# A decoder layer on eight cores: the mixer's last stages, the first gate tile, the own rstds, the first sample columns and the last square are reordered

## Chip, cores and metric

One Trainium2 chip, all 8 cores, each with one prompt sequence (2048 tokens) and 16 of the 128 decode sequences. The metric is the device time of the slowest core, in microseconds (us).

## What is computed

One layer, for a prompt and for single decode tokens ("sample"). Cut to what matters:

```python
h = modulate(rms_norm(x, ln_ffn1_pre), sh1, sc1)
x = x + 0.5 * g1 * rms_norm(swiglu(h, w_gate1, w_up1, w_down1), ln_ffn1_post)
h = modulate(rms_norm(x, ln_mix_pre), shm, scm)
u, y, q, f, v, g = split(h @ w_in)
o_lru = rg_lru(causal_conv(u)) * gelu(y)
o_hg  = rms_norm(hgrn2(q, f, v), norm_w) * silu(g)
x = x + gm * rms_norm(concat(o_lru, o_hg) @ w_out, ln_mix_post)
h = modulate(rms_norm(x, ln_ffn2_pre), sh2, sc2)
x = x + 0.5 * g2 * rms_norm(swiglu(h, w_gate2, w_up2, w_down2), ln_ffn2_post)
# swiglu(h, g, u, d) = (silu(h @ g) * (h @ u)) @ d;  shift, scale, gate = silu(c) @ w_ada + b_ada
```

## The kernel before

Width 1024 is 8 chunks of 128 partitions; the prompt is 4 blocks of 512 tokens. Each engine has one written-out instruction stream, and the streams meet by counting semaphores; `wait_ge` stops everything behind it on its engine.

**Two feed-forward layers, four phases.** Phase p = 2*fi + half (fi the layer, half a pair of blocks). In a phase `tensor_ffn` loops over j = 0..21 (columns of 128) and bi = 0, 1 (blocks); n = (p*22 + j)*2 + bi numbers the groups. Each group is a gate product (8 matmuls 128x512, L933) and an up product (8 matmuls, L946). ScalarE takes the silu of the gate (L1161, in p = 0 a plain copy, L1143, for the first three j), VectorE multiplies by up (L1355). The gate of group n waits for the silu of n-2, the up for the product of n-2. Then come the down products (L1010), in the last phase `tensor_tail` (L827, squares summed at L851).

**Weights** go through a ring of ten tiles of 256 KB. `ring_load` on GpSimd's queue (L433) issues a DMA into a slot once the tile that lay there is freed by a PE count; `tensor_ring` is PE's wait for the landing. Before, both waits (gate tile and up tile) stand ahead of the first gate matmul of a j.

**Head.** The first two blocks are squared and summed; `scalar_rstd` makes rstd (Ln L603, Exp L605). `vector_head_xr` (L657) multiplies x by it: 8 chunks of block 0 and 4 of block 1. Then `vector_ada(k, 0)` (L481, L490) makes the coefficient A from the eight w_ada products (L463), and the chunks of h are made by VectorE (`vector_head_h`: block 0's chunks 0-3 at L667, block 1's chunks 4-7 straight from x at L671) and by ScalarE (`scalar_head_h`, L682 and L686: the others). `tensor_head_h` waits chunk by chunk.

**Half ends.** The down outputs' own squares are summed (`tensor_down_sum`, L569) and `scalar_half_end` makes the two blocks' rstds, both right after the silu of the next phase's group j = 0, bi = 0, thus ahead of the silu of bi = 1. ScalarE loads a function table when it changes between silu and Ln/Exp (ACT_TABLE_LOAD).

**Fourth phase, sample columns.** `tensor_sample_gu` (L1059 gate, L1061 up) multiplies the same two tiles by the 16 sample columns. In p = 3 it stands ahead of the gate of bi = 1 in every j; its input hsT is made by `vector_s1` (L1453 to L1457). Block 1's h for this phase is written by `scalar_shift` (L617).

**Mixer.** `tensor_prompt`, `scalar_prompt` and `vector_prompt` run i = 0..18 over 16 units (block, head). For unit n: o (L2109) closes the attention output; ScalarE squares it (`scalar_hsq`, L2392), PE sums (`tensor_hst`, L2046), then Ln (`scalar_rl`, L2400) and Exp. `scalar_ge` (L2287) is gelu of y (y from L1955); `vector_mixl` (L2690) multiplies it with the recurrence. The output products wo(B, dc) (L2024) of the blocks B = 0..2 are spread over i = 6..17, those of block 3 stand last; each is copied out, squared (`scalar_y`, L2250 and L2260, for block 3 `scalar_square_y`) and summed by stw(B, dc) (L1930). `stx` (L1921) sums squares of x made at L2205. `scalar_post_rstd(2)` (L2236) waits for stw(2, 7). `scalar_shift_h` (L2214) and `vector_scale` (L2517) make h of the next phase. Before, at i = 16 hsq(15) stands behind the four shifts, at i = 17 the product mixl(15) behind the four scalings, and stw(2, 7) ahead of wo(3, 0).

**Tail.** `scalar_tail` copies each group out of PSUM (L867), then squares it (L520); `scalar_tail_rstd` (L884, L886) and `vector_tail` (L895, L898) follow.

Of the kernel before, what the change touches and what calls it, by code (L numbers as in the profile page):

```python
# [660 lines left out]
def vector_head_h(k):  # L661

    dve = k.nc.vector
    dve.wait_ge(k.dve_coef, 1)
    dve.wait_ge(k.dve_tmp, 8)
    for c in range(4):
        dve.tensor_scalar(k.hT[0][:, c, :], k.yv[0][:, c, :], k.A[0][:, c, 0:1], None,  # L667
                          ALU.mult).then_inc(k.dve_h, 1)
    for c in range(4, 8):
        k.n_dve.tmp += 1  # L670
        dve.scalar_tensor_tensor(k.hT[1][:, c, :], k.x[:, 1, c, :], k.A[0][:, c, 0:1], k.rstd[1][:], ALU.mult,  # L671
                                 ALU.mult).then_inc(k.dve_tmp, 1)
    k.n_dve.h += 8


def scalar_head_h(k):

    act = k.nc.scalar
    act.wait_ge(k.dve_coef, 1)
    act.wait_ge(k.dve_tmp, 8)  # L680
    for c in range(4, 8):
        act.activation(out=k.hT[0][:, c, :], in_=k.yv[0][:, c, :], func=AF.Copy,  # L682
                       scale=k.A[0][:, c, 0:1]).then_inc(k.act_h, 1)
    act.wait_ge(k.dve_tmp, 12)
    for c in range(4):
        act.activation(out=k.hT[1][:, c, :], in_=k.yv[1][:, c, :], func=AF.Copy,  # L686
                       scale=k.A[0][:, c, 0:1]).then_inc(k.act_h, 1)
    k.n_act.tmp += 16
# [13 lines left out]


RAW = 3
HS = 5
LATE = {3: 0, 5: 1, 7: 2}
SHIFTS = ((0, 1), (2, 3, 4), (5, 6, 7))

# [40 lines left out]
def gpsimd_ffn(k, fi):  # L749
    if fi == 0:  # L750
        for g in range(8, 16):
            gpsimd_ada(k, g)
    for half in range(2):
        p = 2 * fi + half
        for j in range(NJ):
            ring_load(k, ("gate", p, j), k.wg_d[fi][:, j], (k.pe_gate, (p * NJ + j) * 2 + 2))
            ring_load(k, ("up", p, j), k.wu_d[fi][:, j], (k.pe_up, (p * NJ + j) * 2 + 2))
            if p == 0 and j == 12:
                k.nc.gpsimd.dma_start(out=k.kcm[:], in_=k.kc_d).then_inc(k.ld_kc, 16)
                k.nc.gpsimd.dma_start(out=k.wabd[:], in_=k.wabd_d).then_inc(k.ld_wabd, 16)  # L760
                k.nc.gpsimd.dma_start(out=k.wxbd[:], in_=k.wxbd_d).then_inc(k.ld_wxbd, 16)
            for g in sorted(ada_pieces(fi, half, j)[1]):
                gpsimd_ada(k, g)
            if p == 0 and j in LATE:
                k.n_pool.late += 1
                done = (k.pe_sgu, j - RAW + 1 + k.n_pool.late)
                ring_load(k, ("gate again", LATE[j]), k.wg_d[0][:, LATE[j]], done)
                ring_load(k, ("up again", LATE[j]), k.wu_d[0][:, LATE[j]], done)
            if p == 3 and j >= NJ - LAST_B - 2 and j < NJ - 2:
                gpsimd_last(k, j - (NJ - LAST_B - 2))  # L770
        for dc in range(LAST_B if p == 3 else 0, 12 if p == 1 else 8):
            if p == 3:
                for lo, hi in DPARTS:
                    ring_load(k, ("down", p, dc, lo), k.wd_d[fi][:, dc, lo:hi], (k.pe_down, 48 + 2 * dc + 2), hi - lo)
            else:
                gpsimd_down(k, p, dc)
            if p == 2 and dc < 4:
                for d in (2 * dc, 2 * dc + 1):
                    ring_load(k, ("out", d), k.wout_d[:, d], (k.pe_wo, d + 1))
# [76 lines left out]
def scalar_tail(k):  # L856

    act = k.nc.scalar
    for g, (i, first, dcs) in enumerate(tail_groups()):
        n = TAIL[i][2]  # L860
        act.wait_ge(k.pe_down, 48 + g + 1)
        if g == 0:
            act.wait_ge(k.pe_up, 176)
        if first and i >= 2:
            act.wait_ge(k.st_last[i - 2], 16)
        bank = k.pb[5 + g % 2]
        act.activation(out=k.ylast[i][:, dcs[0]:dcs[-1] + 1, :], in_=bank[:, :].rearrange("p (g n) -> p g n", n=n),  # L867
                       func=AF.Copy).then_inc(k.act_y, 1)
        summed = scalar_square(k, bank[:])
        if first and i:  # L870
            scalar_tail_rstd(k, i - 1, summed - 1)
        if g == 6:
            scalar_s2_rs(k, 2, k.pb[2][:, 0:NS])
    scalar_tail_rstd(k, i, summed)
# [27 lines left out]
def tensor_ffn(k, fi):  # L902
# [13 lines left out]
    for half in range(2):  # L916
        p = 2 * fi + half
        for j in range(NJ):
            wg, wu = tensor_ring(k, ("gate", p, j)), tensor_ring(k, ("up", p, j))
            for bi in range(2):  # L920
                n = (p * NJ + j) * 2 + bi
                pg, pu = k.pb[n % 2], k.pb[2 + n % 2]
                if j == 0 and p:
                    tensor_h_ready(k, p, bi)
                if p == 3 and bi == 1:

                    tensor_sample_gu(k, fi, wg, wu)
                if n >= 2:
                    pe.wait_ge(k.act_silu, n - 1)
                for c in range(8):  # L930
                    if j == 0 and p == 0:
                        tensor_head_h(k, bi, c)
                    mm = pe.matmul(pg[:], wg[:, c, :], k.hT[bi][:, c, :], start=(c == 0), stop=(c == 7))  # L933
                mm.then_inc(k.pe_gate, 1)
                if p == 0 and bi == 0 and j >= RAW:
                    tensor_sample_gu(k, fi, wg, wu)
                if n >= 2:
                    pe.wait_ge(k.dve_act, n - 1)
                if j == 0 and bi == 1 and half == 1:

                    pe.wait_ge(k.dve_s2, 5 * fi + 1)
                if j == 0 and bi == 0 and p == 3:

                    pe.wait_ge(k.act_s1, 8)
                for c in range(8):
                    mm = pe.matmul(pu[:], wu[:, c, :], k.hT[bi][:, c, :], start=(c == 0), stop=(c == 7))  # L946
                mm.then_inc(k.pe_up, 1)
                if n == 88:
                    tensor_stw(k, 3, 7)
                if j == 0 and bi == 0 and half == 1:  # L950

                    tensor_down_sum(k, 2 * fi, 1)
                    if fi == 0:
                        tensor_s2(k, 0, k.pb[5][:, 0:NS])
                if p == 1 and j == 12 and bi == 1:
                    tensor_s1(k, 1, k.pb[4][:, 0:NS])
                if p == 2:
                    tensor_sample(k, 2 * j + bi)
                if half == 0 and bi == 0 and j > 1:
                    tensor_ada_pieces(k, fi, half, j)  # L960
# [66 lines left out]
def tensor_h_ready(k, p, bi):  # L1027

    pe, m = k.nc.tensor, k.m
    if p != 2:  # L1030
        pe.wait_ge(k.act_h, (0, 16, 0, 48)[p] + 8 * bi)
        return
    pe.wait_ge(m["sh"], 24 + 8 * bi)
    pe.wait_ge(m["ys"], 31)
    pe.wait_ge(m["yd"], 7)
    pe.wait_ge(m["ge"], NU)
    pe.wait_ge(m["rl"], NU)
# [27 lines left out]
def tensor_head_h(k, bi, c):  # L1065

    pe = k.nc.tensor
    if bi == 0:
        pe.wait_ge(*((k.dve_h, c + 1) if c < 4 else (k.act_h, c - 3)))
    else:  # L1070
        pe.wait_ge(*((k.act_h, c + 5) if c < 4 else (k.dve_tmp, c + 9)))


def tensor_sample_down(k, fi, dc, wd):
# [50 lines left out]
def scalar_ffn(k, fi):  # L1125
# [8 lines left out]
    for half in range(2):  # L1134
        p = 2 * fi + half
        for j in range(NJ):
            for bi in range(2):
# [23 lines left out]
                act.activation(out=k.sg[n % 2][:], in_=k.pb[n % 2][:], func=AF.Silu).then_inc(k.act_silu, 1)  # L1161
                if n == 89:
                    scalar_post_rstd(k, 3)
                if half == 1 and j == 0 and bi == 0:
                    scalar_half_end(k, fi)
                    if fi == 0:
                        scalar_s2_rs(k, 0, k.pb[5][:, 0:NS])
                if p == 1 and j == 11 and bi == 0:
                    scalar_s1_square(k, 1)
# [134 lines left out]
        scalar_rstd(k, k.pb[4], 7, k.pe_dsum)  # L1304


def scalar_half_end(k, fi):
    for bi in range(2):
        scalar_rstd(k, k.pb[4] if bi == 0 else k.pb[7], 8 * fi + 3 + bi, k.pe_dsum)
        k.n_act.tmp += 8  # L1310


def vector_ffn(k, fi):
    dve = k.nc.vector
    l = 2 * fi
    if fi == 0:
        vector_head_xr(k, 0, range(8))
        vector_head_xr(k, 1, range(4))
        vector_ada(k, 0)
        vector_head_h(k)  # L1320
    for half in range(2):
# [530 lines left out]
def tensor_prompt(k):  # L1852
# [5 lines left out]
    for i in range(NU + 3):  # L1858
# [29 lines left out]
            tensor_stx(k, q, c)  # L1888
        if 0 <= i < NU:
            tensor_d(k, i, 1)  # L1890
        if has_wout(i):
            B, dc = wout_block(i)
            tensor_stw(k, B, dc + 1)
        if 0 <= i < NU:
# [8 lines left out]
    for dc in range(8):  # L1903

        free = ((k.m["scT"], NU), (k.m["st"], NST * NU))[dc] if dc < 2 else (k.m["yd"], dc - 1)
        tensor_wo(k, 3, dc, (k.bH, k.bD)[dc % 2], free)
        if dc:
            tensor_stw(k, 3, dc - 1)
        if dc < 2:
            tensor_stx(k, 3, 6 + dc)  # L1910

# [47 lines left out]
def tensor_f(k, n):  # L1959
    pe, m = k.nc.tensor, k.m  # L1960
    if n < 8 and n % 4 == 0:
        pe.wait_ge(k.act_h, 32 + 2 * n)
    elif n % 4 == 0:
        pe.wait_ge(m["sh"], 8 * (n // 4 - 1))
    if n == 0:
# [150 lines left out]
def scalar_prompt(k):  # L2116
    scalar_entry(k)
    for i in range(1, NU + 3):
# [24 lines left out]
            scalar_Sb(k, i - 1)  # L2143
        if 0 <= i < NU:
            scalar_ub(k, i)
        q, chunks = scale_chunks(i)
        for c in chunks:
            scalar_shift_h(k, q, c)
        if 0 <= i - 1 < NU:
            scalar_hsq(k, i - 1)  # L2150
        if has_wout(i):
            B, dc = wout_block(i)
# [270 lines left out]
def vector_prompt(k):  # L2423
    dve, m = k.nc.vector, k.m

    vector_entry(k)
    for i in range(NU + 3):
        q, chunks = scale_chunks(i)
        for c in chunks:
            vector_scale(k, q, c)  # L2430
# [4 lines left out]
            vector_qT(k, i)  # L2435
        for blk, chunks in RESIDUAL.get(i, ()):
            vector_ffn_residual(k, blk, chunks)
        if 0 <= i - 2 < NU:
            vector_mixl(k, i - 2)
        if 1 <= i < NU:  # L2440
            vector_ktok(k, i)
# [360 lines left out]
```

## Time and profile before

| what | value |
|---|---|
| median of 3 runs | 1464.62 us |
| the 3 runs | 1402.97, 1464.62, 1589.2 us |
| the profiled execution | 1400.98 us |
| its span, slowest core (core 4) | 1399.7 us |
| spans of the 8 cores | 1396.3 to 1399.7 us |
| mean granted TensorE clock of the cores | 0.980 to 0.986 |

The profile is one execution, seen on core 4. Its time is 1.3 us more than its span. Times in rows count from the span's start. PE is TensorE, PEld its weight loads, DVE VectorE, ACT ScalarE, POOL GpSimd.

### The profile page before, as it was taken

How to read it: one execution, taken by the hardware profiler on the slowest of the kernel's cores; microseconds unless marked ns; L12 is line 12 of the kernel's file. 1: busy time of each engine (PE TensorE's matmuls, PEld its weight loads, DVE VectorE, ACT ScalarE, POOL GpSimd, SP SyncE). 2: the span in 40 equal slices, each digit the busy share in tenths (PEclk: the TensorE clock that was granted, in tenths of full speed). 3: DMA queues.
4: the chain of work that ended last, by engine and by line, in shares of the span. 5: the costliest groups of instructions: out<-in, count | busy, mean ns of one | idle time of the engine just before them, and what ended most of it. 6: DMA issues, size and time to landing. Idle time of an engine off the chain costs nothing.

```text
span 1399.7 us, 26281 instructions; the slowest of 8 cores (1396.3 to 1399.7 us)
## 1 busy us (share of the span) xinstructions
PE 1302.7 (93%) x8821; PEld 664.4 (47%) x8821; DVE 688.6 (49%) x1278; ACT 639.0 (46%) x1075; POOL 266.0 (19%) x507
## 2 busy tenths in 40 slices
PE   2999999999999998788998987999999999999997
PEld 1454544444444444444454433344444444444787
DVE  3332222345321565888888888476632345422033
ACT  4321114551121766779987878731233461111122
POOL 2222221122221332111221111111112211121000
PEclk9999999999999999989999999999999999999999
DMA  9999996569996997556676664747965745796112
GB/s 202 155 136 163 138 187 89 71 87 145 140 149 88 143 150 116 73 82 93 99 112 98 96 95 66 108 77 143 196 112 84 114 77 113 150 147 104 22 46 78
DMA packets 93953, 159.09 MB, mean 114 GB/s; under 512 B 10496, under 2 KB 32896, under 8 KB 92672
## 3 DMA queue, kind: packets, MB, share of 16 engines
q0 software_dynamic: 72432, 131.43, 65.5%
q1 hardware_dynamic: 21392, 25.99, 5.9%
q8 instruction: 75, 1.23, 0.3%
q14 instruction: 54, 0.44, 0.1%
HBM read 275.73 MB, written 13.05 MB: 206 GB/s over the span
## 4 chain that ended last, share of the span: by engine, by line
PE 73%; DVE 8%; ACT 7%; issue 7%; DMA 3%; DVEq 1%; ACTq 0%; POOL 0%; POOLq 0%
PE pb L933 21%; PE pb L946 21%; PE pb L1010 11%; PE pb L827 6%; PE pb L1955 5%; DMA ring<-w_ada 3%; PE pb L2024 2%; DVE tmp L639 2%; PE pb L2012 2%; DVE regC L2602 1%; ACT sqm L540 1%; PE pb L463 1%; DVE regC L2678 1%; ACT regA L617 1%; DVE sg L2534 1%
## 5 line engine op out<-in xcount | busy, mean ns | idle before, releaser
L933 PE MATMUL pb<-regA,ring 128*128 128x512 bf16 x1408 | 335.7, 381 | 5.1 <-DVE regA L667 3.2
L946 PE MATMUL pb<-regA,ring 128*128 128x512 bf16 x1408 | 332.8, 379 | 0.7 <-ACT rs L1261 0.7
L1010 PE MATMUL pb<-regC,ring 128*128 128x512 bf16 x1056 | 231.6, 379 | 0.2 <-ACT sqm L540 0.2
L1161 ACT ACTIVATE sg<-pb 128x512 f32<-128x512 f32 x132 | 78.7, 597 | 313.4 <-PE pb L933 310.2
L1355 DVE TENSOR_TENSOR regC<-sg,pb 128x512 bf16<-128x512 f32 x132 | 90.7, 688 | 264.7 <-PE pb L946 239.2
L946 PEld LDWEIGHTS pb<-regA,ring 128*128 128x128 bf16 x1408 | 136.3, 98 | 163.5 <-issue 2.7
L933 PEld LDWEIGHTS pb<-regA,ring 128*128 128x128 bf16 x1408 | 131.7, 98 | 154.8 <-issue 10.2
L1955 PE MATMUL pb<-regA,ring 128*128 128x512 bf16 x640 | 159.4, 395 | 4.4 <-DVE regC L2567 2.2
L1010 PEld LDWEIGHTS pb<-regC,ring 128*128 128x128 bf16 x1056 | 102.1, 98 | 121.6 <-issue 0.5
L1955 PEld LDWEIGHTS pb<-regA,ring 128*128 128x128 bf16 x640 | 61.1, 101 | 76.0 <-issue 20.5
L433 POOL DMA_DIRECT2D ring<-w_down x105 | 55.5, 530 | 207.7 <-PE pb L1010 118.7
L433 POOL DMA_DIRECT2D ring<-w_gate x91 | 48.4, 532 | 243.7 <-PE pb L933 208.4
L433 POOL DMA_DIRECT2D ring<-w_in x96 | 50.7, 528 | 207.1 <-PE pb L1955 143.6
L433 POOL DMA_DIRECT2D ring<-w_up x91 | 48.6, 534 | 134.3 <-PE pb L946 44.4
L1156 ACT ACTIVATE sg<-pb,regB 128x512 f32<-128x512 f32 x38 | 26.1, 687 | 104.7 <-DVE regB L1431 54.3
L1350 DVE SCALAR_TENSOR_TENSOR regC<-pb,regB,sg 128x512 bf16<-128x512 f32 x38 | 28.5, 751 | 83.7 <-PE pb L946 79.5
L433 POOL DMA_DIRECT2D ring<-w_ada x72 | 38.3, 536 | 149.0 <-PE pb L933 89.4
L562 DVE TENSOR_TENSOR sg<-sg,sqm 128x512 f32<-128x512 f32 x36 | 24.9, 692 | 83.7 <-ACT sqm L540 83.7
L1195 ACT ACTIVATE regB<-pb 128x512 f32<-128x512 f32 x48 | 28.4, 592 | 81.6 <-PE pb L1010 81.5
L2024 PE MATMUL pb<-regB,ring 128*128 128x512 bf16 x256 | 61.7, 385 | 0.4 <-DVE regC L2615 0.2
L2602 DVE SCALAR_TENSOR_TENSOR regC<-regC,pb 128x128 f32<-128x128 f32 x128 | 44.3, 346 | 13.3 <-PE pb L2087 3.1
L827 PE MATMUL pb<-regC,regB 128*128 128x256 bf16 (+1 forms) x550 | 50.4, 251 | 0.0
(287 smaller groups left out, 1622.2 us busy)
## 6 DMA issues: line engine op xcount, KB each, us to landing
ring<-w_in POOLq DMA_DIRECT2D x96, 256.0 KB, 4.9
ring<-w_gate POOLq DMA_DIRECT2D x91, 256.0 KB, 6.8
ring<-w_up POOLq DMA_DIRECT2D x91, 256.0 KB, 6.6
ring<-w_ada POOLq DMA_DIRECT2D x72, 256.0 KB, 7.5
ring<-w_down POOLq DMA_DIRECT2D x70, 256.0 KB, 6.3
ring<-w_out POOLq DMA_DIRECT2D x40, 256.0 KB, 4.7
xT_sb<-xT SPq DMA_DIRECT2D x4, 2048.0 KB, 14.0
ring<-w_down POOLq DMA_DIRECT2D x35, 192.0 KB, 5.8
```

Of the source, the lines that this page charges most:

```text
L433: pool.dma_start(out=k.ring[i % NR][:, 0:n, :], in_=src).then_inc(k.ld_ring[i % NR], 16)
L827: mm = pe.matmul(py[:, o * n:(o + 1) * n], w[dc][j // 8][:, j % 8, :], k.actT[bi][:, j, t:t + n], start=(j == 0), stop=(j == NJ - 1))
L933: mm = pe.matmul(pg[:], wg[:, c, :], k.hT[bi][:, c, :], start=(c == 0), stop=(c == 7))
L946: mm = pe.matmul(pu[:], wu[:, c, :], k.hT[bi][:, c, :], start=(c == 0), stop=(c == 7))
L1010: mm = pe.matmul(py[:], wd[j // 8][:, j % 8, :], k.actT[bi][:, j, :], start=(j == 0), stop=(j == NJ - 1))
L1161: act.activation(out=k.sg[n % 2][:], in_=k.pb[n % 2][:], func=AF.Silu).then_inc(k.act_silu, 1)
L1195: act.activation(out=k.yv[bi][:, dc, :], in_=k.pb[5 + g % 2][:], func=AF.Copy).then_inc(k.act_y, 1)
L1350: dve.scalar_tensor_tensor(k.actT[bi][:, j, :], k.pb[2 + n % 2][:], k.gub[:, 2 * j + 1:2 * j + 2], k.sg[n % 2][:], ALU.add, ALU.mult).then ...
L1355: dve.tensor_tensor(k.actT[bi][:, j, :], k.sg[n % 2][:], k.pb[2 + n % 2][:], ALU.mult).then_inc(k.dve_act, 1)
L1955: mm = pe.matmul(bank[:], w[:, c, :], h[:, c, :], start=(c == 0), stop=(c == 7))
L2024: mm = pe.matmul(bank[:], w[:, c, :], k.mixT[B % 2][:, c, :], start=(c == 0), stop=(c == 7))
L2602: dve.scalar_tensor_tensor(u.St[:, c, :] if c < 7 else S[:], u.St[:, c - 1, :] if c else S[:], u.A8[:, c:c + 1], k.bD[:, c % 4 * 128:c % 4 ...
```

## The change

1. Head: VectorE makes two chunks of x times rstd fewer for block 1, then five chunks of block 0's h (4 before) and six of block 1's (4 before); ScalarE makes 3 and 2 (4 and 4 before). Semaphore counts follow.
2. PE waits for the up tile of each j only after the first gate product.
3. The two own rstds are made one after each of the first two silus, no longer both after the first.
4. In the fourth phase the sample columns of j = 0 come after the up product of bi = 1 (before: ahead of bi = 1's gate); those two tiles are freed by the sample product.
5. Mixer's end: hsq(15) ahead of i = 16's shifts, mixl(15) ahead of i = 17's scalings, stw(2, 7) after wo(3, 0).
6. The tail's last group is squared first, then copied.

```diff
--- before.py
+++ after.py
@@ -663,14 +663,14 @@
     dve.wait_ge(k.dve_tmp, 8)
-    for c in range(4):
+    for c in range(5):
         dve.tensor_scalar(k.hT[0][:, c, :], k.yv[0][:, c, :], k.A[0][:, c, 0:1], None,
                           ALU.mult).then_inc(k.dve_h, 1)
-    for c in range(4, 8):
+    for c in range(2, 8):
         k.n_dve.tmp += 1
...
                                  ALU.mult).then_inc(k.dve_tmp, 1)
-    k.n_dve.h += 8
+    k.n_dve.h += 5
@@ -678,11 +678,11 @@
     act.wait_ge(k.dve_tmp, 8)
-    for c in range(4, 8):
+    for c in range(5, 8):
         act.activation(out=k.hT[0][:, c, :], in_=k.yv[0][:, c, :], func=AF.Copy,
                        scale=k.A[0][:, c, 0:1]).then_inc(k.act_h, 1)
-    act.wait_ge(k.dve_tmp, 12)
-    for c in range(4):
+    act.wait_ge(k.dve_tmp, 10)
+    for c in range(2):
         act.activation(out=k.hT[1][:, c, :], in_=k.yv[1][:, c, :], func=AF.Copy,
@@ -702,7 +702,7 @@
 RAW = 3
-HS = 5
+HS = 6
 LATE = {3: 0, 5: 1, 7: 2}
@@ -753,8 +753,9 @@
         for j in range(NJ):
-            ring_load(k, ("gate", p, j), k.wg_d[fi][:, j], (k.pe_gate, (p * NJ + j) * 2 + 2))
-            ring_load(k, ("up", p, j), k.wu_d[fi][:, j], (k.pe_up, (p * NJ + j) * 2 + 2))
+            n = (p * NJ + j) * 2 + 2
+            ring_load(k, ("gate", p, j), k.wg_d[fi][:, j], (k.pe_sgu, NJ + 1) if n == 134 else (k.pe_gate, n))
+            ring_load(k, ("up", p, j), k.wu_d[fi][:, j], (k.pe_sgu, NJ + 1) if n == 134 else (k.pe_up, n))
             if p == 0 and j == 12:
@@ -864,9 +865,13 @@
         bank = k.pb[5 + g % 2]
+        last = g == len(tail_groups()) - 1
+        if last:
+            summed = scalar_square(k, bank[:])
         act.activation(out=k.ylast[i][:, dcs[0]:dcs[-1] + 1, :], in_=bank[:, :].rearrange("p (g n) -> p g n", n=n),
                        func=AF.Copy).then_inc(k.act_y, 1)
-        summed = scalar_square(k, bank[:])
+        if not last:
+            summed = scalar_square(k, bank[:])
         if first and i:
@@ -916,13 +921,13 @@
         for j in range(NJ):
-            wg, wu = tensor_ring(k, ("gate", p, j)), tensor_ring(k, ("up", p, j))
+            wg, wu = tensor_ring(k, ("gate", p, j)), None
             for bi in range(2):
...
                     tensor_h_ready(k, p, bi)
-                if p == 3 and bi == 1:
+                if p == 3 and bi == 1 and j:
@@ -932,6 +937,8 @@
                 mm.then_inc(k.pe_gate, 1)
+                if bi == 0:
+                    wu = tensor_ring(k, ("up", p, j))
                 if p == 0 and bi == 0 and j >= RAW:
@@ -945,6 +952,9 @@
                 mm.then_inc(k.pe_up, 1)
+                if p == 3 and n == 133:
+
+                    tensor_sample_gu(k, fi, wg, wu)
                 if n == 88:
@@ -1028,7 +1038,7 @@
     if p != 2:
-        pe.wait_ge(k.act_h, (0, 16, 0, 48)[p] + 8 * bi)
+        pe.wait_ge(k.act_h, (0, 13, 0, 45)[p] + 8 * bi)
         return
@@ -1066,9 +1076,9 @@
     if bi == 0:
-        pe.wait_ge(*((k.dve_h, c + 1) if c < 4 else (k.act_h, c - 3)))
+        pe.wait_ge(*((k.dve_h, c + 1) if c < 5 else (k.act_h, c - 4)))
     else:
-        pe.wait_ge(*((k.act_h, c + 5) if c < 4 else (k.dve_tmp, c + 9)))
+        pe.wait_ge(*((k.act_h, c + 4) if c < 2 else (k.dve_tmp, c + 9)))
@@ -1161,9 +1171,9 @@
                     scalar_post_rstd(k, 3)
-                if half == 1 and j == 0 and bi == 0:
-                    scalar_half_end(k, fi)
-                    if fi == 0:
+                if half == 1 and j == 0:
+                    scalar_half_end(k, fi, bi)
+                    if fi == 0 and bi == 0:
                         scalar_s2_rs(k, 0, k.pb[5][:, 0:NS])
@@ -1304,10 +1314,9 @@
-def scalar_half_end(k, fi):
-    for bi in range(2):
-        scalar_rstd(k, k.pb[4] if bi == 0 else k.pb[7], 8 * fi + 3 + bi, k.pe_dsum)
-        k.n_act.tmp += 8
+def scalar_half_end(k, fi, bi):
+    scalar_rstd(k, k.pb[4] if bi == 0 else k.pb[7], 8 * fi + 3 + bi, k.pe_dsum)
+    k.n_act.tmp += 8
@@ -1315,7 +1324,7 @@
         vector_head_xr(k, 0, range(8))
-        vector_head_xr(k, 1, range(4))
+        vector_head_xr(k, 1, range(2))
         vector_ada(k, 0)
@@ -1888,7 +1897,7 @@
             tensor_d(k, i, 1)
-        if has_wout(i):
+        if has_wout(i) and i < NU + 1:
             B, dc = wout_block(i)
@@ -1904,8 +1913,7 @@
         tensor_wo(k, 3, dc, (k.bH, k.bD)[dc % 2], free)
-        if dc:
-            tensor_stw(k, 3, dc - 1)
+        tensor_stw(k, *((3, dc - 1) if dc else (2, 7)))
         if dc < 2:
@@ -1959,7 +1967,7 @@
     if n < 8 and n % 4 == 0:
-        pe.wait_ge(k.act_h, 32 + 2 * n)
+        pe.wait_ge(k.act_h, 29 + 2 * n)
     elif n % 4 == 0:
@@ -2143,10 +2151,12 @@
             scalar_ub(k, i)
+        if i >= NU and i - 1 < NU:
+            scalar_hsq(k, i - 1)
         q, chunks = scale_chunks(i)
...
             scalar_shift_h(k, q, c)
-        if 0 <= i - 1 < NU:
+        if 0 <= i - 1 < NU - 1:
             scalar_hsq(k, i - 1)
@@ -2425,6 +2435,8 @@
     for i in range(NU + 3):
+        if i == NU + 1:
+            vector_mixl(k, i - 2)
         q, chunks = scale_chunks(i)
@@ -2435,7 +2447,7 @@
             vector_ffn_residual(k, blk, chunks)
-        if 0 <= i - 2 < NU:
+        if 0 <= i - 2 < NU - 1:
             vector_mixl(k, i - 2)
...
             vector_ktok(k, i)
```

## Rows read from the trace of the kernel before

**Rows 1.** The page, busy time by engine over the span.
```profile
PE 1302.7 (93%) x8821; PEld 664.4 (47%) x8821; DVE 688.6 (49%) x1278; ACT 639.0 (46%) x1075; POOL 266.0 (19%) x507
```

**Rows 2.** The page, the chain that ended last, by engine.
```profile
PE 73%; DVE 8%; ACT 7%; issue 7%; DMA 3%; DVEq 1%; ACTq 0%; POOL 0%; POOLq 0%
```

**Rows 3.** Timeline, core 4, the head: start, duration, engine, line, tiles, [idle before, releaser].
```profile
5.84 0.60 POOL L433 DMA_DIRECT2D ring<-w_gate  x1
6.36 0.61 POOL L433 DMA_DIRECT2D ring<-w_up  x1
...
32.18 2.50 DVE L657 TENSOR_TENSOR regB<-xT_sb,rstd 128x512 f32<-128x512 f32 x4 [4.01 <-ACT rstd L605]
...
34.60 0.29 DVE L481 TENSOR_TENSOR modpart<-pb,cst_sb 128x136 f32<-128x136 f32 x1
...
35.47 1.68 DVE L667 TENSOR_SCALAR regA<-regB,Acoef 128x512 bf16<-128x512 f32 x4 [0.18 <-DVE Acoef L490]
...
36.88 3.57 PE L933 MATMUL pb<-regA,ring 128*128 128x512 bf16 x8 [3.20 <-DVE regA L667]
...
42.15 1.89 PE L933 MATMUL pb<-regA,ring 128*128 128x512 bf16 x8
```

**Rows 4.** DMA issues, core 4, the first gate and up tile: size, issue to landing.
```profile
ring<-w_gate POOLq DMA_DIRECT2D x1, 256.0 KB, 29.5
...
ring<-w_up POOLq DMA_DIRECT2D x1, 256.0 KB, 30.3
```

**Rows 5.** Timeline, core 2, PE's first and second gate group.
```profile
35.75 3.57 PE L933 MATMUL pb<-regA,ring 128*128 128x512 bf16 x8 [2.75 <-DMA ring<-w_up]
...
41.78 1.89 PE L933 MATMUL pb<-regA,ring 128*128 128x512 bf16 x8
```

**Rows 6.** Timeline, core 4, the start of the second phase.
```profile
297.06 0.63 ACT L605 ACTIVATE rstd<-rstd 128x512 f32<-128x512 f32 x1 [0.37 <-ACT rstd L603]
...
297.60 0.67 ACT L603 ACTIVATE rstd<-pb,eps_col 128x512 f32<-128x512 f32 x1
...
300.77 1.09 ACT L1161 ACTIVATE sg<-pb 128x512 f32<-128x512 f32 x2
301.52 1.89 PE L933 MATMUL pb<-regA,ring 128*128 128x512 bf16 x8 [1.33 <-ACT sg L1161]
...
305.37 1.89 PE L933 MATMUL pb<-regA,ring 128*128 128x512 bf16 x8
```

**Rows 7.** Timeline, core 4, the mixer's end.
```profile
866.03 0.38 PE L2046 MATMUL pb<-regC,ones_h 128*128 128x512 bf16 x1 [3.29 <-ACT regC L2392]
...
874.26 0.90 PE L1921 MATMUL pb<-sqm,ones_d 128*128 128x512 bf16 x2 [2.47 <-ACT sqm L2205]
...
875.99 3.62 PE L2024 MATMUL pb<-regB,ring 128*128 128x512 bf16 x16
...
881.43 1.89 PE L2024 MATMUL pb<-regB,ring 128*128 128x512 bf16 x8
881.89 1.28 ACT L2236 ACT_TABLE_LOAD   x1
```

**Rows 8.** Timeline, core 6, wo(2, 6) and wo(3, 0).
```profile
873.64 1.06 PE L2024 MATMUL pb<-regB,ring 128*128 128x512 bf16 x2
...
881.13 1.89 PE L2024 MATMUL pb<-regB,ring 128*128 128x512 bf16 x8
```

**Rows 9.** Timeline, core 4, the start of the fourth phase.
```profile
1144.74 0.72 ACT L617 ACTIVATE regA<-tmp,shiftT 128x512 bf16<-128x512 f32 x1 [1.69 <-DVE tmp L639]
...
1146.02 0.35 PE L1059 MATMUL pb<-hsT,ring 128*128 128x16 bf16 x8 [1.51 <-DVE hsT L1457]
...
1146.42 3.52 PE L933 MATMUL pb<-regA,ring 128*128 128x512 bf16 x8
```

**Rows 10.** Timeline, core 4, the tail's last group.
```profile
1390.33 0.60 ACT L867 ACTIVATE regA<-pb 128x512 f32<-128x512 f32 x1 [1.54 <-PE pb L827]
1390.83 0.59 ACT L520 ACTIVATE sqm<-pb 128x512 bf16<-128x512 f32 x1
```

## The prediction

> **What bounds the kernel now.** I read the page first: TensorE (PE) is busy for 1302.7 us of a 1399.7 us span, 93% [rows 1]. The chain that ended last says the same from the other side: 73% of it is PE, 8% VectorE, 7% ScalarE [rows 2]. No other engine is busy for half the span, so no edit here can give much: the change takes away no matmul and no byte. All it can win is PE's idle time and PE's time at the lower clock. I then went through PE's row in the timeline for idle gaps, and read the neighbours of each gap that an edit touches. The sum is over six small places.
>
> **Head (edits 1 and 2).** PE's first gate group starts at 36.88 [rows 3]. The row names VectorE's L667, but that group's first product was there about 0.48 us after 35.47, so at 35.95. What came last was the up tile: issued at 6.36, landed 30.3 later, at 36.66 [rows 3, 4]. On core 2 the same gap is put down to the up tile directly [rows 5]. The gate tile landed at 5.84 + 29.5 = 35.34. After the change PE waits for that tile and for the products. VectorE does two chunks fewer of L657, 2 x 2.50/4 = 1.25 us, before the coefficient step that began at 34.60; the eight w_ada products, which that step also needs, leave it at least half of this. With 0.6 us or more the first h is there at 35.35 or earlier, so PE starts at about 35.4: 1.48 us earlier. What VectorE gains in work behind that (one more L667, two more of block 1) lies beside PE: block 1's h is needed only two groups later, at 42.15 before [rows 3], and VectorE would be done near 41. If that cover went, each late chunk would cost PE up to 0.7.
>
> The 1.48 is not all gained. These matmuls run at the lower of the two clocks (1.2 GHz): 3.57 for a group that takes 1.89 at the higher one [rows 3, 5]. Core 2 started 1.13 earlier than core 4 (35.75 against 36.88) and reached its second gate group only 0.37 earlier (41.78 against 42.15) [rows 3, 5]: the clock's rise did not come forward with the start. If it stays where it is, half is gained, 0.74; if it comes with it, all. I take 1.1. Elsewhere edit 2 only moves a wait for a tile that is there on this core: 0 (bounds 0 and 1.5 gained, one up gap like that of core 2's head, since gate work of 1.7 us would cover it).
>
> **Second phase (edit 3).** Before, silu, then both rstds and the sample's, then silus again at 300.77; PE waits 1.33 us for one and goes on at 301.52 [rows 6]. The second rstd costs 0.67 + 0.63 = 1.30 [rows 6]; moved away, the silu starts at 299.47 and PE, 0.75 behind it as before, at 300.22. So 1.30 is won. But the second rstd now stands between this silu and the next, with two more table loads: 0.62 (silu) + 1.28 (load, as in the last of [rows 7]) + 0.67 + 0.37 + 0.63 (Ln, gap, Exp [rows 6]) + 1.28 (load) = 4.85. The next silu starts at 304.32, and the gate group that needs it, two groups behind, at 305.07. That group ran at 305.37 before [rows 6]. Left of 1.30: 0.30; I take 0.25 and call the bounds 0 and 0.5. The wait is not gone but moved to the next gate. Behind ScalarE's silu wait VectorE's product and the residual additions, with slack here.
>
> The Trainium skill says otherwise of the price: ScalarE: Activation LUTs, section "What ACT_TABLE_LOAD costs", gives about 1283 ns for the load plus about 1380 ns of drain at every switch of set. By it each of the two added switches would cost 1.38 more than my term. This case's row has the load at 1.28, as the page does [rows 7]; a drain stands in no row of mine. By the page my 4.85 would be 7.6 and this place would lose 2.5.
>
> **Mixer's end (edit 5).** Here PE idles 3.29 ahead of hst and 2.47 ahead of stx [rows 7]. hsq first removes most of the 3.29, since o was long done: some 2.4. But ScalarE's list (shifts, copies, squares, Ln/Exp, gelu, the squares of x) is the same in length and now begins with a wait for o, so I count its end some 0.3 to 0.5 later up to gelu of unit 15, where the earlier y takes back about as much. PE's work comes forward, ScalarE's does not: the hole ahead of stx grows from 2.47 to about 4.5. Then mixl first delays the scalings by one product (0.7), of which the shifts lose some 0.25; and stw(2, 7) behind wo(3, 0) lands one product later than its square. The next thing on the path is the table load at 881.89, ahead of the rstd that waits for stw(2, 7) [rows 7]. wo(3, 0) starts earlier (879.95 by my count against 881.43), is 1.73 long, and then comes stw, 0.38: the load moves to 882.2, 0.3 later. With no change of clock the edit thus loses 0.3.
>
> The clock decides more. After the hole of 2.47 it stayed up on core 4: wo(2, 6) and wo(2, 7) take 3.62 together [rows 7]. On core 6 it fell here: from wo(2, 6) to wo(3, 0) 881.13 - 873.64 = 7.49 [rows 8] against 881.43 - 875.99 = 5.44 [rows 7], so 2.05 more. With a hole longer than any of these I expect the fall ahead of wo(2, 6) on most cores. Of its 2.05, some 0.4 is covered by PE's waits: 1.65 in all. I take 1.6 lost; bounds are 1.5 gained (the whole advance of wo(3, 0) carried on) and 3.6 lost (0.3 and two falls).
>
> **Fourth phase (edits 3 and 4).** The sample's gate columns start at 1146.02 after an idle 1.51 for hsT, and the gate group behind them takes 3.52 instead of 1.89 [rows 9]: 1.6 is the clock. With the columns later, the gate of bi = 1 is held by block 1's h, whose last shift ends at 1144.74 + 0.72 = 1145.46 [rows 9]. It starts at 1145.6, 0.8 earlier; the columns' 0.40 comes back two groups later, so 0.4 is left. If the clock stays up, 1.6 more, less 0.35 because the split rstd again makes a later silu late: 1.65. If it falls, the late silu is hidden and 0.4 stands. The hole shrinks from about 2.4 to 2.0; I take the middle, 1.1. GpSimd's ring waits longer for these two tiles by the columns' place, but earlier in time than before: nothing.
>
> **Tail (edit 6).** Copy starts at 1390.33, square at 1390.83 [rows 10]; PE's sum and Ln hang on the square. Square first gives 0.50, and the copy (0.60) then runs beside PE's sum. Bounds 0.4 and 0.5.
>
> **Sum**, on the profiled execution: -1.1 - 0.25 + 1.6 - 1.1 - 0.5 = -1.35, 1400.98 to 1399.6. By the bounds it is 1394.7 to 1403 (best and worst terms never come all together). The median of the three runs shown is 63.6 above the profiled execution, while the lowest, 1402.97, is 2.0 above. One profile can't say where that comes from, and no term of mine touches it; I carry it unchanged: 1464.62 - 1.35 = 1463.3. That this gap need not come again is why the range reaches down to the profiled basis.
>
> **Rivals.**
> (a) No fall ahead of wo(2, 6): y(15) and the two wo behind it break the hole well enough, as at the 2.47 hole on core 4. Mixer's end +0.3 instead of 1.6: sum -2.65, 1398.3 (median 1462.0). Against: the hole is longer. 25%.
> (b) The other side, slower: the clock falls twice at the mixer's end, ahead of wo(2, 6) and again in the wait ahead of stw(3, 0), which grows as ScalarE's rstd comes later while PE's wo(3, 1) doesn't. Cost 0.3 + 2 x 1.65 = 3.6, sum +0.65, 1401.6 (median 1465.3). It decides as soon as the mixer's end costs over 2.95, what the other places give. For: core 6, where one fall came after the shorter hole; against: that second wait is under 2 us. 20%.
> (c) A silu that comes late by a dearer table switch: two added switches, each followed by a pause before its function, so that the gate behind waits. From the rows such a pause is 0 to 0.4 (the gap of [rows 6]); with 0.4 it is 0.8 at each of two places, sum +0.25, 1401.2. 3%. By the page's drain it would be 2 x 2.76 = 5.5 on top, 1405.1.
> (d) Forecast, one fall at the mixer's end: 50%. The remaining 2% is for something not seen.
>
> **Chances.** A measurement of this kernel tells about 2% (28 us here) from no change. All cases lie within 6 us of before, so within 2%: 0.95; faster by more 0.03, slower by more 0.02, for what no row shows. Range: 1395 (best terms, on the profiled basis) to 1475 (forecast on the median with 12 us for its runs' spread); a median drawn higher, as the run of 1589.2 allows, is in what is left out. On the profiled basis the forecast's own range is 1397 to 1402.
>
> **What would show it.** Head: first gate group near 35.4, second within 0.7 to 1.5 earlier than 42.15. Second phase: gap of 1.33 gone, a gap of about 1 one j later. Mixer: hst near 863.6 on core 4's clock, a hole of 4 or more ahead of stx, wo(2, 6) and (2, 7) at half clock, load at L2236 1.5 or more later. Fourth phase: L933 of bi = 1 starting at once behind the last shift, 1.9 or 3.5 long. Tail: Ln 0.5 sooner. I am wrong if the mixer's end gains, or if the silus of j = 1 are not late.

## The result and the profile after

| | before | after |
|---|---|---|
| median of 20 runs, us | 1401.4 | 1399.3 |
| profiled execution, mean of the eight spans, us | 1397.2 | 1394.5 |

The ratio after to before is 0.9982, with a 95% interval of 0.9975 to 0.9989: 2.5 us faster, between 1.5 and 3.5. Runs more than 1.5% above the fastest, as the 1464.62 and the 1589.2 of the first table, are left out of it. The page hardly shows this:

```profile
PE 1304.1 (93%) x8821; PEld 664.3 (48%) x8821; DVE 688.6 (49%) x1279; ACT 642.3 (46%) x1076; POOL 266.0 (19%) x507
PE 72%; DVE 9%; ACT 8%; issue 7%; DMA 4%; DVEq 1%; POOL 0%; ACTq 0%; POOLq 0%
```

PE's 93% is that of [rows 1], its 72% of the chain one point under [rows 2]. For a change this small one cuts all eight cores' timelines at the starts of the same PE groups, and compares stretch by stretch (each number below is such a difference of starts, in us; the last row runs from an end):

| stretch | before | after |
|---|---|---|
| to the second gate group (mean) | 42.22 | 40.94 |
| from there to the second phase's first gate, n = 44 (mean) | 246.64 | 247.10 |
| second phase's start, from n = 44 to n = 48 (median) | 16.14 | 15.58 |
| n = 48 to the wx product of the mixer's last unit (mean) | 545.49 | 545.30 |
| mixer's end, from there to the third phase's first gate | 46.15 on 7, 48.76 on core 6 | 48.0 on 7, 46.43 on core 3 |
| third phase, to the fourth's first gate | 240.05 | 240.05 |
| fourth phase, to the tail | 165.72 on 7, 164.02 on core 6 | 163.38 on 8 |
| end of the last down product (L827, after: L828) to the end (mean) | 9.49 | 9.07 |

As means: -1.28 + 0.46 - 0.56 - 0.19 + 1.37 - 2.13 - 0.42 = -2.75, and the means of the spans differ by 2.75. The rows of core 4, in the timeline (start, duration, engine, line, operation, tiles, count, idle ahead and what ended it). The head:

```profile
31.96 1.29 DVE L657 TENSOR_TENSOR regB<-xT_sb,rstd 128x512 f32<-128x512 f32 x2 [4.17 <-ACT rstd L605]
...
34.05 2.07 DVE L667 TENSOR_SCALAR regA<-regB,Acoef 128x512 bf16<-128x512 f32 x5 [0.18 <-DVE Acoef L490]
34.68 3.50 PE L938 MATMUL pb<-regA,ring 128*128 128x512 bf16 x8 [2.10 <-DVE regA L667]
...
39.74 1.89 PE L938 MATMUL pb<-regA,ring 128*128 128x512 bf16 x8
```

PE starts at 34.68 instead of 36.88 on this core (mean of eight 35.27 for 36.58) and its second gate group at 39.74 instead of 42.15 [rows 3]: the rise of the clock came with the start here; over the eight cores the start is 1.31 earlier and the second group 1.28. Second phase:

```profile
296.46 0.60 ACT L1171 ACTIVATE sg<-pb 128x512 f32<-128x512 f32 x1
297.08 1.28 ACT L603 ACT_TABLE_LOAD   x1
298.37 0.69 ACT L603 ACTIVATE rstd<-pb,eps_col 128x512 f32<-128x512 f32 x1
299.15 0.63 ACT L605 ACTIVATE rstd<-rstd 128x512 f32<-128x512 f32 x1
299.80 1.28 ACT L1171 ACT_TABLE_LOAD   x1
301.09 1.08 ACT L1171 ACTIVATE sg<-pb 128x512 f32<-128x512 f32 x2
302.05 1.67 PE L938 MATMUL pb<-regA,ring 128*128 128x512 bf16 x7 [0.84 <-ACT sg L1171]
```

The wait of 1.33 [rows 6] is gone and a shorter one stands a j later. It shows as 0.84 on core 4, where the record of the group's first matmul is missing (x7); on cores 0, 1, 5 and 6, where all eight are there, it is 0.60 to 0.63. Each function begins 0.01 behind its table load, and each load 0.02 behind the function ahead of it. The Trainium skill (ScalarE: Activation LUTs, section "What ACT_TABLE_LOAD costs") adds some 1.38 us of drain to each switch; by the load's 1.28 the trace agrees, by the drain it does not. Mixer's end:

```profile
857.65 0.38 PE L2054 MATMUL pb<-regC,ones_h 128*128 128x512 bf16 x1 [0.89 <-ACT regC L2402]
857.88 1.89 PE L2032 MATMUL pb<-regB,ring 128*128 128x512 bf16 x8
861.67 1.89 PE L1963 MATMUL pb<-regA,ring 128*128 128x512 bf16 x8 [1.90 <-ACT sqm L2270]
...
867.91 1.10 PE L1929 MATMUL pb<-sqm,ones_d 128*128 128x512 bf16 x2 [4.14 <-ACT sqm L2215]
...
870.23 1.06 PE L2032 MATMUL pb<-regB,ring 128*128 128x512 bf16 x2
871.50 4.33 PE L2032 MATMUL pb<-regB,ring 128*128 128x512 bf16 x13 [0.22 <-issue]
875.88 1.89 PE L2032 MATMUL pb<-regB,ring 128*128 128x512 bf16 x8
878.13 1.28 ACT L2246 ACT_TABLE_LOAD   x1
881.49 0.38 PE L1938 MATMUL pb<-sqm,ones_d 128*128 128x512 bf16 x1 [1.56 <-ACT sqm L2270]
```

The hole of 3.29 shrank to 0.89, a new one of 1.90 stands ahead of the y product (L1963), and the one of 2.47 grew to 4.14 [rows 7]: 5.76 idle before, 6.93 after. Behind the last hole wo(2, 6) and wo(2, 7) take 871.50 + 4.33 - 870.23 = 5.6 instead of the 3.62 of [rows 7].

The kernel before had a fall of the clock here too, on all eight cores, one that [rows 7] don't show: behind the 3.29 hole the granted clock is at its lower level for 3.4 us, and the output product there takes 3.26:

```profile
866.27 3.26 PE L2024 MATMUL pb<-regB,ring 128*128 128x512 bf16 x8
869.32 2.25 PE L1955 MATMUL pb<-regA,ring 128*128 128x512 bf16 x8
```

After the change that fall is gone from all eight (1.89 at 857.88). On seven cores there is one of 6.8 us behind the 4.14 hole in its place. Core 3, whose mixer's end took 46.43, has it too, but the clock is back after 3.4 us (868.2 to 871.6), so the two products need 4.12:

```profile
870.57 4.12 PE L2032 MATMUL pb<-regB,ring 128*128 128x512 bf16 x16
874.78 1.89 PE L2032 MATMUL pb<-regB,ring 128*128 128x512 bf16 x8
```

Fourth phase and tail:

```profile
1140.31 0.72 ACT L617 ACTIVATE regA<-tmp,shiftT 128x512 bf16<-128x512 f32 x1 [1.69 <-DVE tmp L639]
1141.28 1.89 PE L938 MATMUL pb<-regA,ring 128*128 128x512 bf16 x8 [1.21 <-ACT regA L617]
...
1144.72 0.35 PE L1069 MATMUL pb<-hsT,ring 128*128 128x16 bf16 x8
...
1383.96 0.60 ACT L520 ACTIVATE sqm<-pb 128x512 bf16<-128x512 f32 x1 [1.59 <-PE pb L828]
1384.45 0.59 ACT L871 ACTIVATE regA<-pb 128x512 f32<-128x512 f32 x1
```

The gate of bi = 1 takes 1.89, not 3.52 [rows 9]; the square no longer stands behind the copy [rows 10].

### The profile page after: what moved, and what is told of

Its sections match the earlier page's. It is cut to its first block, busy times and chain, and to the rows that moved or that the text cites. A ratio compares the mean times of both kernels' runs of the same rounds, so it can differ in the third digit from the quotient of the medians.

```text
span 1398.0 us, 26283 instructions; the slowest of 8 cores (1391.5 to 1398.0 us)
## 1 busy us (share of the span) xinstructions
PE 1304.1 (93%) x8821; PEld 664.3 (48%) x8821; DVE 688.6 (49%) x1279; ACT 642.3 (46%) x1076; POOL 266.0 (19%) x507
## 4 chain that ended last, share of the span: by engine, by line
PE 72%; DVE 9%; ACT 8%; issue 7%; DMA 4%; DVEq 1%; POOL 0%; ACTq 0%; POOLq 0%
PE pb L938 21%; PE pb L953 20%; PE pb L1020 11%; PE pb L828 6%; PE pb L1963 4%; DMA ring<-w_ada 4%; PE pb L2032 2%; DVE tmp L639 2%; DVE regC L2614 1%; PE pb L2020 1%; ACT sqm L540 1%; DVE regC L2690 1%; PE pb L463 1%; ACT regA L617 1%; DVE sg L2546 1%
## 5 line engine op out<-in xcount | busy, mean ns | idle before, releaser
L953 PEld LDWEIGHTS pb<-regA,ring 128*128 128x128 bf16 x1408 | 136.7, 98 | 164.0 <-issue 3.8
L1963 PE MATMUL pb<-regA,ring 128*128 128x512 bf16 x640 | 158.9, 394 | 4.6 <-ACT sqm L2270 3.3
L1963 PEld LDWEIGHTS pb<-regA,ring 128*128 128x128 bf16 x640 | 60.6, 100 | 75.1 <-issue 19.0
L433 POOL DMA_DIRECT2D ring<-w_gate x91 | 48.4, 532 | 244.2 <-PE pb L938 197.7
L433 POOL DMA_DIRECT2D ring<-w_in x96 | 50.7, 528 | 205.5 <-PE pb L1963 142.7
L433 POOL DMA_DIRECT2D ring<-w_up x91 | 48.6, 534 | 134.9 <-PE pb L953 43.1
L828 PE MATMUL pb<-regC,regB 128*128 128x256 bf16 (+1 forms) x550 | 50.4, 251 | 0.0
```

Of the source, the lines that this page charges most:

```text
L433: pool.dma_start(out=k.ring[i % NR][:, 0:n, :], in_=src).then_inc(k.ld_ring[i % NR], 16)
L828: mm = pe.matmul(py[:, o * n:(o + 1) * n], w[dc][j // 8][:, j % 8, :], k.actT[bi][:, j, t:t + n], start=(j == 0), stop=(j == NJ - 1))
L1963: mm = pe.matmul(bank[:], w[:, c, :], h[:, c, :], start=(c == 0), stop=(c == 7))
```

## Experiments

Means of the eight spans in the profiled execution: before 1397.2, after 1394.5. "Mixer's end" and "fourth phase" are the stretches of the table. Edits: head (1), up tile (2), split (3), samples (4), mixer (5), tail (6).

### The mixer's end

**no_mixer: all but edit 5.**
```diff
 # against after
-        if i >= NU and i - 1 < NU:
-            scalar_hsq(k, i - 1)
...
-        if i == NU + 1:
-            vector_mixl(k, i - 2)
...
-        tensor_stw(k, *((3, dc - 1) if dc else (2, 7)))
```


> The changed kernel with all three parts of its mixer's end undone. My theory: the mixer's end loses 1.9 us on cores whose clock falls ahead of wo(2, 6) and 0.3 on the others, so the stretch from the last unit's wx product to the third phase's first gate group goes back from 48.0 to 46.15 us, and the whole is 1.5 to 2.0 us faster than the changed kernel, about 4.3 us faster than before (ratio 0.997). Rival: the stretch is given back later or the long holes cost nothing on the path, then the ratio stays at 0.998.

Ratio to before 0.9964 (0.9951 to 0.9976), mean span 1393.0. Mixer's end 46.05 on all eight cores, the fourth phase 163.38. On core 4:

```profile
873.43 0.89 PE L1930 MATMUL pb<-sqm,ones_d 128*128 128x512 bf16 x2 [2.47 <-ACT sqm L2214]
875.16 3.62 PE L2033 MATMUL pb<-regB,ring 128*128 128x512 bf16 x15
```

Edit 5 costs 1.9 in its place, and the other five give more than the whole change: the mean span is 1.5 below that of the changed kernel, the lower end of what was expected.

**mixer_alone: before with edit 5.**


> The kernel before with only the mixer's end changed. My theory: the same stretch is 48.0 us on cores whose clock falls ahead of wo(2, 6) and 46.4 on the others, against 46.15 before; all other stretches as before; the whole 1.5 to 1.9 us slower than before (ratio 1.001). Rival: the mixer's end only loses in company of the other edits (as they shift the clock's phase), then the stretch is 46.4 or less on most cores and the ratio 1.000.

Ratio 1.0002 (0.9991 to 1.0012). The mixer's end took 48.0 to 48.3 on six cores and 46.7 to 46.8 on cores 0 and 7, where the clock was at its lower level for 3.4 us and not 6.8. No core was without a fall behind the 4.14 hole. But the fourth phase, which this kernel leaves as it was, took 164.05 on exactly those six and 165.65 on cores 0 and 7. The 2.0 lost in one place came back as 1.65 in another that nobody had touched, against the expectation of "all other stretches as before":

```profile
1147.69 0.34 PE L1059 MATMUL pb<-hsT,ring 128*128 128x16 bf16 x8 [1.51 <-DVE hsT L1457]
1148.09 1.89 PE L933 MATMUL pb<-regA,ring 128*128 128x512 bf16 x7
```

The idle of 1.51 is the one of [rows 9] to the hundredth, and the clock held.

**fill_hole: after, with 16 matmuls of constants (3.6 us) in the hole.** They add work, whose product is not read.
```diff
+        if i == NU:
+            tensor_filler(k, k.bH, 16)
```


> The changed kernel with 16 matmuls of constants (128x512, 3.5 us at the higher clock, into a bank that is overwritten later) in the PE hole of 4.13 us ahead of the last unit's stx. They compute nothing that is used. If the loss at the mixer's end is the clock's fall, the stretch goes from 48.0 to 46.4 us on all cores and wo(2, 6) and wo(2, 7) take 3.6 together. If it is ScalarE's order, the stretch stays at 48.0 although PE is warm; if the filler is late itself, it grows above 48.

Ratio 0.9972 (0.9962 to 0.9982), mean span 1393.0. Mixer's end 46.13 to 46.36 on all eight.

```profile
866.09 3.62 PE L1926 MATMUL pb<-resets,ones_d 128*128 128x512 bf16 x15
870.38 0.89 PE L1937 MATMUL pb<-sqm,ones_d 128*128 128x512 bf16 x2 [0.68 <-ACT sqm L2223]
872.11 3.62 PE L2040 MATMUL pb<-regB,ring 128*128 128x512 bf16 x16
```

The order is the same and the hole full, and the clock stays up through the whole mixer's end on all eight cores: 48.0 - 46.34 = 1.7 is what the 6.8 us fall costs. The other 46.34 - 46.05 = 0.3 is the new order against no_mixer, which still has the fall behind its 3.29 hole. There ScalarE waits for the slow products twice (0.44 and 0.37 on core 4), so by itself the order may cost up to some 0.8 more, as an estimate from these two waits; no run separates it.

**hsq_only** (the changed kernel with edit 5 cut to its hsq part) and **mixl_stw_only** (the changed kernel with edit 5 without it), one execution each.


> The changed kernel with, of the mixer's end, only the earlier square of o. Theory: it alone makes the 4.1 us hole ahead of stx and the clock's fall, so the stretch from the last wx product to the third phase is 47.7 to 48.0 on most cores. Rival: the fall needs the later stw(2, 7) as well, then 46.1 to 46.4.

> The changed kernel with the earlier product mixl and stw(2, 7) behind wo(3, 0), but the square of o where it was. Theory: the hole ahead of stx stays at 2.5, the clock up, and the stretch is 46.05 plus 0.2 to 0.4, as the table load ahead of the rstd now waits for a sum that stands behind wo(3, 0). Rival: letting wo(3, 0) start earlier gains, then it is under 46.0.

hsq_only: 48.11 to 48.40 on all eight, a little above the expectation. mixl_stw_only: 46.00 to 46.16 on six, 48.4 to 48.5 on two. So it is hsq's place that makes the 4.14 hole and the fall behind it; the other two moves cost 0.1. The two cores are a case like core 6 before: with hsq in its old place a second fall, ahead of wo(2, 6), came on 11 of the 64 cores of eight kernels.

### The fourth phase

**samples_alone: before with edit 4.**


> The kernel before with only the fourth phase's first sample columns moved behind the up product of bi = 1. Theory: the stretch from the fourth phase's first gate group to the tail goes from 165.72 to 163.7 (0.4 by the shorter hole, 1.6 by the clock that stays up) on all cores, the whole 1.9 us faster than before (ratio 0.9986). Rival: the clock stays up in the changed kernel only because the mixer's end shifted its phase, then the stretch is 165.3 on most cores.

Ratio 0.9994 (0.9984 to 1.0005). Fourth phase 164.01 on all eight: -1.71. At the mixer's end, whose code is that of before, three cores had the second fall (48.6 to 48.7) and five had not, 0.6 more as a mean, and the stretch from the second gate group to n = 44 was 0.6 longer too. Together they hide the gain in the ratio: the means of the spans differ by 0.5 where 1.9 was expected.

**delay_p2: before, with nine constant matmuls (1.94 us) ahead of the first gate group of the third phase.** They add work and change nothing else; the stages are those of one execution.
```diff
+                if n == 88:
+                    for _ in range(9):
+                        pe.matmul(pg[:], k.ones_d[:], k.resets[:], start=True, stop=True)
```


> The kernel before with nine matmuls of constants (1.94 us at the higher clock, overwritten, used by nothing) right ahead of the third phase's first gate group. It asks why the fourth phase's stretch was 164.0 instead of 165.7 us on just those cores whose clock had fallen ahead of wo(2, 6). If the chip's moment of lowering the clock is tied to earlier changes of the clock, so that work shifted by about 2 us against it meets it elsewhere, the fourth phase's stretch is 164.0 on most cores, and the delay costs 0.2 to 0.3 us in all. If only a fall itself does that, it stays 165.7 and the delay costs 1.9.

The group n = 88 is the third phase's first, so the 1.94 shows ahead of it: 48.0 to 48.1 on five cores, 50.5 to 50.7 on three, those where the clock fell a second time at the mixer's end. The fourth phase took 164.0 on all eight. Core 5:

```profile
1145.59 0.34 PE L1062 MATMUL pb<-hsT,ring 128*128 128x16 bf16 x8 [1.49 <-DVE hsT L1460]
1145.99 1.89 PE L936 MATMUL pb<-regA,ring 128*128 128x512 bf16 x8
```

A pure shift of the later work by 1.94 us against everything ahead of it took the fourth phase's fall away. On the five cores the sum of the two stretches rose by only 1.94 - 1.71 = 0.2, as expected.

### Head, up tile and split

**head_alone** (edit 1), **up_alone** (edit 2), one execution each.


> The kernel before with only the head's new division of h between VectorE and ScalarE. Theory: PE still waits for the up tile ahead of its first gate group, so it starts when that tile lands, about 35.2 to 36.7 on the eight cores, some 0.4 earlier than before's median of 36.4, and the second gate group comes 0 to 0.5 earlier than 42.2. Rival: the products were the later of the two on most cores, then the first gate group starts at 35.3 as in the changed kernel.

> The kernel before with only the wait for the up tile moved behind the first gate product. Theory: the first gate group starts with the first product of h, 35.4 to 36.2, about 0.5 earlier than before, the second group 0 to 0.5 earlier than 42.2; head and up edit each give less than half of the 1.3 that they give together, as two conditions stand ahead of one start. Rival: one of them gives it all.

Second gate group at 41.89 and 41.38 (means; before 42.22, both edits 40.94): -0.33 and -0.84. So edit 2 gives well over half of the 1.28, where each was expected to give less. The four kernels with the head of before have means of 42.2 to 42.45 here, the six with both edits 40.6 to 41.2: the 0.33 is not far outside that scatter. With the up wait moved alone, core 4 still waits for a tile, now the gate's:

```profile
35.70 3.57 PE L933 MATMUL pb<-regA,ring 128*128 128x512 bf16 x8 [2.67 <-DMA ring<-w_gate]
```

**warm_head: no_mixer with seven constant matmuls behind the last three w_ada product groups, ahead of the first gate.** They add work.
```diff
+            if n >= 5:
+                tensor_filler(k, k.pb[2], 2 if n < 7 else 3)
```


> The kernel without the mixer's end (no_mixer) plus 7 matmuls of constants (128x512, into a bank that is overwritten later; they compute nothing that is used) in PE's idle gaps of the head: two behind each of the sixth and seventh w_ada product group, three behind the eighth. Theory: the head's first two groups are slow because PE idles between the w_ada products, so the clock comes up while h is still being made: the second gate group starts at 38.5 to 39.5 instead of 40.7 and the whole is 1.2 to 2 us faster than no_mixer (ratio about 0.995). Rival: the rise hangs on something else than PE's work just before, then the second gate group stays at 40.7 or comes later by the filler.

Ratio 0.9981 (0.9971 to 0.9991), so not the expected 1.2 to 2 us faster than no_mixer, which has 0.9964 (0.9951 to 0.9976). The intervals overlap, so that it is slower is not shown. On core 4 part of the first group runs at the higher clock already:

```profile
32.58 0.81 PE L1927 MATMUL pb<-resets,ones_d 128*128 128x512 bf16 x3
34.41 2.61 PE L940 MATMUL pb<-regA,ring 128*128 128x512 bf16 x8 [1.02 <-DVE regA L667]
38.58 1.89 PE L940 MATMUL pb<-regA,ring 128*128 128x512 bf16 x8
```

The second gate group came at 39.72 instead of no_mixer's 40.64 (38.5 to 39.5 was expected), and the stretch behind it took 248.97 instead of 247.57. PE waits for DMAs there, nearly all of them w_ada's tiles: means 2.65 per core, 1.90 in no_mixer. Core 7 in the window 45 to 292 (us in total, times, longest):

```profile
PE pb L463 <- DMA ring<-w_ada: 5.1, 4, 1.9
```

On the same core before it was 0.4 in one wait. But this stretch's mean says little about the head. In all thirteen kernels together, 20 of 104 cores had a fall of the clock in it, each within 7 us behind such a wait, and took 249.3 to 253.4; the 84 others took 244.9 to 248.6. Cores without the fall have the same mean with the old head (246.68) and with the new one (246.60), and in warm_head too (246.68). With a fall were 5 of 32 cores of the kernels with the old head (none of the eight of before), 9 of 48 with the new one (two of them in no_mixer), and 4 of 8 in warm_head. So the earlier start is not given back by the work itself; whether the constant matmuls make these waits and falls more frequent, eight cores can't say. Between 160 and 210 us the DMA engines are busy about all of the time (share 0.99 to 1.02).

**no_split: all but edit 3.**


> The changed kernel with both own rstds made after the first silu again. My theory: the second phase's stretch up to its third gate pair goes from 15.58 back to 16.14 us (0.56 lost, of which I had forecast 0.25), and the fourth phase's start, 20.63 from its first gate group to the sample columns of j = 2, changes by -0.1 to +0.3, since there the split only swaps one late silu for another. Ratio to before about 0.9985. Rival: the split matters more in the fourth phase, then that stretch grows by 1 or more.

Second phase's start 16.13 instead of 15.58: the split gives 0.55 there. Fourth phase 163.67 instead of 163.38: it gives 0.3 there as well, where I had it cost 0.35. The expectation was between -0.1 and +0.3 there. Mean span 1395.8, ratio 0.9982 (0.9971 to 0.9994), the same as the whole change's within the interval.

## Why the prediction was right and wrong

**The failed step** is the last one of the sum: "I carry it unchanged". The profiled basis gave 1399.6 and the median came out at 1399.3; the 63.6 between the profiled execution and the median of three runs did not come again, for either kernel (before: 1401.4 over twenty, 0.4 above its profiled execution). The lowest of the three, 1402.97, stood 2.0 above the profiled execution and was the row to trust: here the gap belonged to the runs, not to the kernel. The range covered both readings, the point took the wrong one, so 1463.3 missed by 64 us while the change itself was 1.2 us out (-1.35 forecast, -2.5 measured). That 1399.6 lies so close to 1399.3 is partly luck, since the terms missed in both directions, as follows. The sum's low bound, 1394.7, is not what its best terms give: they give 1395.35 without edit 2's 1.5 and 1393.85 with it.

**Mixer's end, +1.6 (0.3 without the clock).** Right in size and in its main step: +1.9 on a core where the clock newly falls ahead of wo(2, 6), +1.37 as a mean because core 6 had that fall already. The hole was forecast at about 4.5 and was 4.14, and fill_hole shows that the 6.8 us fall costs 1.7. What the prediction did not see is the fall behind the 3.29 hole in the kernel before. Edit 5 did not add a fall, it exchanged a short one, of which PE's wait behind it covered a part, for a longer one; "the earlier y takes back about as much" is part of this. Rival (b), two falls, occurred on no core. Nor did rival (a), no fall: core 3 had one too, half as long.

**Fourth phase, -1.1.** Mis-sized, the largest miss among the stages: -2.34 on the seven cores with the fall before, -2.13 as a mean. I took the middle between 0.4 and 1.65. The clock stayed up on all eight, as the second branch had it (-1.71 with edit 4 alone), and the split added 0.3 (no_split) where I had it take 0.35 away. The last 0.3 comes with edit 1: in head_alone the phase took 165.35 on all eight cores and not 165.72 (up_alone 165.70), as PE's wait ahead of the first up product is 0.32 instead of 0.69; why ScalarE is earlier there was not found out. The rows bear edit 4 out beyond one execution: in the eight kernels that have it none of 64 cores fell there, in the five without it 24 of 40. Why it keeps the clock up is only partly settled. delay_p2 shows that the old order with its full idle of 1.5 can keep it too, if it comes 1.94 us later, so a shorter hole is not the only thing that counts; and no run separates the shorter hole (1.21) from the 16-column products no longer standing behind it.

**Second phase, -0.25.** Mis-sized: -0.56. The wait moved to the next gate as foreseen, but the chain forecast at 4.85 was 301.09 - 296.46 = 4.63: the pause of 0.37 between Ln and Exp, taken from [rows 6], was 0.09. Rival (c), a dearer switch, did not occur: each function starts 0.01 behind its load.

**Head, -1.1.** -1.28 at the second gate group, within the bounds 0.74 and 1.48; the clock's rise did follow. The sum counted this gain as kept, and it was: the mean of the stretch behind it grew by 0.46, but that is core 1 alone (250.24, against 246.2 to 246.9 on the rest). Core 1 waited 3.2 us for w_ada tiles, against 1.2 to 1.7 on the others; behind two such waits (0.83 and 0.88) the clock fell at 189.9, and its gate and up group took 5.1 instead of 3.45. Kernels with the old head had the same on 5 of 32 cores. Since core 1 was the slowest, this also lengthened the profiled execution (1399.35 us).

**Tail, -0.5.** -0.42 as a mean, the lower of the two bounds.

The likeliest case, one fall at the mixer's end, is what happened, though the kernel before had one as well. That the sum came out at -2.5 to -2.8, the size of rival (a), is mostly because the fourth phase gave 1.0 more than its term as a mean, and the second phase 0.3 more.

The best versions are those in which edit 5's fall is absent: no_mixer, the change without edit 5, 5.0 us below before (ratio 0.9964), and fill_hole (0.9972); their intervals overlap and their mean spans are the same. Yet edit 5 alone costs nothing measurable, because its fall at the mixer's end goes with none in the fourth phase (six cores of mixer_alone), and edit 4 spares that one anyway.

## What to carry to other kernels

Where a late group of ScalarE's work gates PE, moving one of PE's inputs forward can move PE's idle time without shortening it (5.76 before, 6.93 after at the mixer's end); look at the longest hole that results, and at the granted clock behind every hole, before the change too. Try an edit both alone and taken out of the whole: when two edits remove the same loss, each alone looks worth little or a third looks free. Before a stretch's longer mean is put down to an edit, look whether it comes from one core: a wait on a DMA and the clock's fall behind it gave core 1 its 3.6 us, in a stretch where the other cores took what they took before. With runs that scatter by 200 us, use the lowest run or the profiled execution as the base, and not a median of three.

## What the runs showed of the hardware

Where the granted clock falls hangs on when the work comes, not only on the idle ahead: the same sequence with 1.5 idle fell on seven cores before and on none of eight after a delay of 1.94 us.

At the mixer's end the clock fell behind the 3.29 hole on all 64 cores of the eight kernels that have it, and on none of the 40 where it is 0.89. Behind the 4.14 hole it fell on all 32 cores that have it unfilled, for 6.8 us on 28 and for 3.4 us on four. Behind the 2.47 hole it fell on 11 of 64: one before, three each in samples_alone and delay_p2, two in mixl_stw_only, one each in head_alone and up_alone, none in no_mixer and warm_head. On those eleven the first fall had begun 13.8 us or more behind the last unit's wx product; on 51 of the 53 others it had begun 13.7 or less behind it.

Matmuls of constants can hold the clock: with 3.6 us of them in a hole of 4.1 it stayed up on all eight cores, and 5.6 us of output products became 3.62 again.

Both levels are seen whole (a group of eight takes 3.5 at 1.2 GHz and 1.89 at 2.4 GHz), with all eight cores at work and a mean grant of 0.98; no trace shows a third level.
